# A layer with three token mixers on eight cores: another order of light and heavy weight steps, and one more buffer

**Profile.** One profiled execution on the slowest core, in us unless ns is written; L12 is line 12 of the kernel. 1 busy time (PEld: TensorE's weight loads), 2 busy tenths in 40 slices (PEclk: granted clock), 3 DMA queues, 4 the chain that ended last, 5 costly groups with the idle time before them and its releaser, 6 DMA issues.

```text
span 858.6 us, 7196 instructions; the slowest of 8 cores (854.0 to 858.6 us)
## 1 busy us (share of the span) xinstructions
PE 694.9 (81%) x3098; PEld 291.0 (34%) x3098; DVE 146.1 (17%) x244; ACT 134.3 (16%) x216; POOL 8.8 (1%) x20
## 2 busy tenths in 40 slices
PE   4899999999999999999996666656666666666665
PEld 3555554455555455455331111111111111111111
DVE  4851277231402213210100000000000000000000
ACT  5741222231423323110100000000000000000000
POOL 0000000120000000000000000000000000000000
PEclk9999999999999999999999999999999999999999
DMA  8998679687999999999999999999999999999996
GB/s 277 341 347 275 232 249 282 211 284 233 324 292 315 310 315 308 342 346 346 329 344 343 347 326 345 348 347 329 341 345 345 332 342 345 343 340 336 343 344 231
DMA packets 37902, 272.09 MB, mean 317 GB/s; under 512 B 4336, under 2 KB 4336, under 8 KB 5104
## 3 DMA queue, kind: packets, MB, share of 16 engines
q1 hardware_dynamic: 37872, 271.65, 94.0%
HBM read 271.11 MB, written 0.52 MB: 316 GB/s over the span
## 4 chain that ended last, share of the span: by engine, by line
DMA 50%; PE 47%; ACT 1%; SPq 1%; issue 0%; DVE 0%
DMA raw<-w 50%; PE banks L743 21%; PE banks L787 4%; PE banks L774 4%; PE banks L788 3%; PE banks L789 3%; PE banks L775 3%; PE banks L776 3%; PE banks L749 1%; PE banks L736 1%; ACT xc L829 1%; PE banks L644 0%; PE banks L657 0%; PE banks L683 0%; PE banks L665 0%; PE banks L636 0%
## 5 line engine op out<-in xcount | busy, mean ns | idle before, releaser
L743 PE MATMUL banks<-raw,f_st 128*64 128x512 f32 x512 | 125.3, 610 | 70.8 <-DMA raw<-w 68.8
L743 PE MATMUL banks<-raw,h2T 128*64 128x512 f32 x512 | 124.0, 604 | 69.3 <-DMA raw<-w 59.1
L743 PE MATMUL banks<-raw,own 128*64 128x512 f32 x576 | 137.3, 606 | 0.0
L743 PEld LDWEIGHTS banks<-raw,f_st 128*64 128x64 f32 x512 | 31.4, 137 | 163.2 <-DMA raw<-w 122.8
L743 PEld LDWEIGHTS banks<-raw,h2T 128*64 128x64 f32 x512 | 31.7, 136 | 156.4 <-DMA raw<-w 103.5
L1065 DVE TENSOR_TENSOR w_lo<-raw,w_hi 128x512 fp32r<-128x512 f32 (+1 forms) x68 | 45.4, 673 | 173.9 <-ACT w_hi L839 173.5
L743 PEld LDWEIGHTS banks<-raw,own 128*64 128x64 f32 x576 | 36.8, 136 | 72.7 <-issue 72.6
L787 PE MATMUL banks<-w_hi,all_hi 128*128 128x512 f32 x128 | 55.0, 429 | 3.6 <-ACT k_g L946 3.6
L774 PE MATMUL banks<-all_hi,w_hi 128*128 128x512 f32 x128 | 53.2, 416 | 0.0
L839 ACT ACTIVATE w_hi<-raw 128x512 fp32r<-128x512 f32 (+1 forms) x68 | 40.7, 611 | 64.2 <-PE banks L789 34.6
L788 PE MATMUL banks<-w_hi,all_lo 128*128 128x512 f32 x128 | 50.4, 394 | 0.0
(11 more groups left out here) (187 smaller groups left out, 421.2 us busy)
## 6 DMA issues: line engine op xcount, KB each, us to landing
raw<-w SPq DMA_DIRECT2D x252, 1024.0 KB, 32.4
xc<-xT SPq DMA_DIRECT2D x4, 1024.0 KB, 14.7
cst<-cst SPq DMA_DIRECT2D x1, 937.0 KB, 22.3
own<-xoT SPq DMA_DIRECT2D x1, 640.0 KB, 20.9
raw<-w SPq DMA_DIRECT2D x1, 512.0 KB, 5.4
x_res<-xres SPq DMA_DIRECT2D x1, 512.0 KB, 23.1
out<-y SPq DMA_DIRECT2D x2, 256.0 KB, 15.6
cst<-cst SPq DMA_DIRECT2D x1, 8.0 KB, 1.8
```

The lines of the kernel that those rows point to most:

```text
L743: mm = pe.matmul(acc[T * half:T * half + T, :], stationary(name, k), block_of[:, GC * s + S * half:GC * s + S * half + S], start=k == 0, s ...
```

**Old kernel.**

- time, median of 3 runs: 861.46 us (861.33 to 862.37)
- profiled execution: time, span of its slowest core: 860.41 us, 858.6 us
- spans of the eight cores: 854.0 to 858.6 us
- PE busy over the span: 694.9 us (81%)
- DVE, ACT busy: 146.1 us (17%), 134.3 us (16%)
- DMA: 272.09 MB, mean 317 GB/s
- chain that ended last: DMA 50%, PE 47%

**Task.**

```python
D_MODEL, SEQ, CHUNK, ATTN_HEADS, HEAD_DIM, IDX_HEADS, IDX_DIM, TOPK = 2048, 512, 64, 8, 128, 8, 64, 128
h = rmsnorm(x, norm1)
proj = h @ w_in                      # 2048 x 11336, float32
u_pool, c_b, c_c, c_x, q, k, v, qi, ki, wi, gate_logits = split(proj)
a = multiscale_pool(u_pool, pool_w, pool_scale)        # trailing windows 2, 4, 8, 16
bconv = c_b * causal_conv3(c_c * c_x, conv_w)
# indexer: score[t,s] = sum_h wi[t,h] relu(qi[t,h] . ki[s]); the best 128 chunk-causal keys of each row
c = softmax_over_picked(rmsnorm(q) @ rmsnorm(k).T) @ v
g = sigmoid(gate_logits)             # 3 x 2048 for each row
merged = g0 * (a @ w_pool_out) + g1 * (bconv @ w_conv_out) + g2 * (c @ w_attn_out)
x = x + merged @ w_o
h2 = rmsnorm(x, norm2)
x = x + square(relu(h2 @ w_ff1)) @ w_ff2               # 2048 x 8192 x 2048
```

**Patch.** The light units of the whole projection and mixer stage go into one list. The heavy steps are the first sixteen value steps, then the keys of heads 1 to 7; they are taken two at a time, each pair followed by four light steps. The sixteen steps of the second half of the values come last, with no light step among them. One more buffer is placed over score, work, mask and nat, free once the last probabilities are turned; x_res and mT move from there to the place of the split weights, and x_res is loaded behind the unit that waits for the last value step. Key 0 accumulates in bank 7 and no longer in bank 3, the early halo columns use the alternating banks 4 and 5, and bank 3 joins the spare banks of the key stage.

```diff
--- before.py
+++ after.py
@@ -74,19 +74,15 @@
 
     slots = [s for pair in zip(row("ki", 0), row("k", 0)) for s in pair]
     values = [[("vals", g, k // QUARTERS, k % QUARTERS) for k in range(KT)] for g in range(GROUPS_V)]
-    light = steps(("idx", 0), KH) + steps(("q", 0), KH)
-    for heavy, unit in zip(values[0], light):
-        slots += [heavy, unit]
-    light = steps(("halo", 0), KH) + steps(("halo", 1), KH // 2)
+    light = steps(("idx", 0), KH) + steps(("q", 0), KH) + steps(("halo", 0), KH) + steps(("halo", 1), KH // 2)
     for name in (("gate", 0), ("pool", 0), ("gate", 1), ("pool", 1), ("gate", 2), ("conv", 0),
                  ("gate", 3), ("conv", 1), ("gate", 4), ("gate", 5)):
         light += steps(name, KH if name[0] == "gate" else PW // P // 2)
-    heavy = [s for h in range(1, HEADS) for s in row("k", h)] + values[1]
-    done = 0
-    for n, h in enumerate(heavy):
-        until = -(-(n + 1) * len(light) // len(heavy))
-        slots += light[done:until] + [h]
-        done = until
+    heavy = values[0] + [s for h in range(1, HEADS) for s in row("k", h)]
+    while heavy:
+        slots += heavy[:2] + light[:4]
+        heavy, light = heavy[2:], light[4:]
+    slots += values[1]
     attn = [steps(("attn", h), KH // 2) for h in range(2)]
     slots += attn[0][:2] + attn[1][:2] + attn[0][2:] + attn[1][2:]
     for h in range(2):
@@ -291,7 +287,7 @@
     for n in range(-1, NS):
         s = SLOTS[n]
         if n >= 0 and s[0] == "rows" and s[3] == 0:
-            take(s[1:3], 5 if s[1] == "ki" else 3 if s[2] == 0 else s[2] % 2, n)
+            take(s[1:3], 5 if s[1] == "ki" else 7 if s[2] == 0 else s[2] % 2, n)
         elif n >= 0 and s[0] == "vals" and s[2:] == (0, 0):
             for b in range(KB):
                 take(("v", s[1], b), b, n)
@@ -299,11 +295,12 @@
             take(s[1], acc, n)
             acc = 9 - acc
             if s[1][0] == "halo":
-                take(("early", s[1][1]), 3, n)
+                take(("early", s[1][1]), acc, n)
+                acc = 9 - acc
         if n > VALUE_END[1]:
             spare = (0, 1, 2, 3, 6, 7)
         elif HEAVY[FIRST_K] <= n < VALUE_AT[1, 0] - 12:
-            spare = (2, 6, 7)
+            spare = (2, 3, 6, 7)
         else:
             spare = (6, 7)
         for step in PE_AFTER.get(n, []):
@@ -317,14 +314,16 @@
 
 LOADS = [("unit", 0), ("x", 0), ("unit", 1), ("x", 1), ("x", 2), ("x", 3), ("own", 0), ("cst", 0)]
 LOADS += [("unit", u) for u in range(2, NU)]
-RAWS, KEY_RAWS, X_RAWS = 9, 2, KT // 2
+RAWS, KEY_RAWS, MASK_RAWS, X_RAWS = 9, 2, 1, KT // 2
+EARLY_RAWS = RAWS + KEY_RAWS + MASK_RAWS
 
 
 def ring():
 
     free = [(-1.0, b, None) for b in range(RAWS)]
     free += [(LOGITS_AT + 1.0, RAWS + b, ("keys", 0)) for b in range(KEY_RAWS)]
-    free += [(VALUE_AT[1, 2 * i + 1] + 0.0, RAWS + KEY_RAWS + i, ("values", 2 * i + 1)) for i in range(X_RAWS)]
+    free += [(LOGITS_AT + 5.0, RAWS + KEY_RAWS, ("mask", 0))]
+    free += [(VALUE_AT[1, 2 * i + 1] + 0.0, EARLY_RAWS + i, ("values", 2 * i + 1)) for i in range(X_RAWS)]
     count, out = {}, {}
     for load in LOADS:
         if load[0] != "unit":
@@ -384,6 +383,8 @@
         w_hi = [at(f"w_hi{i}", [P, S], F32R) for i in range(PARTS)]
         w_lo = [at(f"w_lo{i}", [P, S], F32R) for i in range(PARTS)]
         f_st = at("f_st", [P, FF // P, T], F32, B)
+        x_res = at("x_res", [P, 2, S], F32, B)
+        mT = at("mT", [P, KT, T], F32, B + 4 * KBY)
 
         A = region(64)
         all_hi = [at(f"all_hi{k}", [P, S], F32R, A + 4 * KBY * k) for k in range(KT)]
@@ -418,8 +419,6 @@
         score, work, mask, nat = [at(n, [P, S], F32, E4 + 2 * KBY * i)
                                   for i, n in enumerate(("score", "work", "mask", "nat"))]
         probs = [score, work]
-        x_res = at("x_res", [P, 2, S], F32, E4)
-        mT = at("mT", [P, KT, T], F32, E4 + 4 * KBY)
 
         xc = [at(f"xc{c}", [P, 4, S], F32, e) for c, e in enumerate((E3, E2, E1, E4))]
 
@@ -430,7 +429,8 @@
                                    for i, n in enumerate(("k_ms", "k_r", "k_nt", "r_row2"))]
         own_sq = at("own_sq", [P, KT, TH], F32, E5 + 8 * KBY)
         raw += [at(f"raw{RAWS + i}", [P, UNIT], F32, E5 + 8 * KBY * i) for i in range(KEY_RAWS)]
-        raw += [at(f"raw{RAWS + KEY_RAWS + i}", [P, UNIT], F32, A + 8 * KBY * i) for i in range(X_RAWS)]
+        raw += [at(f"raw{RAWS + KEY_RAWS}", [P, UNIT], F32, E4)]
+        raw += [at(f"raw{EARLY_RAWS + i}", [P, UNIT], F32, A + 8 * KBY * i) for i in range(X_RAWS)]
 
         E6 = region(5)
         own = at("own", [P, KT, TH], F32, E6)
@@ -529,6 +529,8 @@
                     kind, i = before
                     if kind == "keys":
                         sp.wait_ge(logit_ready, PAIRS)
+                    elif kind == "mask":
+                        await_small(sp, ("prob_turn", PAIRS - 1))
                     elif kind == "values":
                         await_slot(sp, VALUE_AT[1, i])
                     elif UNITS[i][0] == "cols":
@@ -548,8 +550,7 @@
                     sp.dma_start(cst[:, C_HEAD:], cst_dram[:, C_HEAD:]).then_inc(cst_landed, 16)
                 else:
                     load_unit(i)
-                    if i == UNIT_AT[unit_of(SLOTS[VALUE_END[1]])]:
-                        await_small(sp, ("prob_turn", PAIRS - 1))
+                    if RING["unit", i][2] == ("values", KT - 1):
                         sp.dma_start(x_res[:], xres).then_inc(res_landed, 16)
 
             for n in range(2):
```

**Outcome.** Faster: a run takes 3.2% less time than it did.

The changed kernel takes 834.67 us (median of four, 832.06 to 836.23) against 861.91 us for the kernel before on the same chip: ratio 0.968, 95% interval 0.9654 to 0.9707, some 27 us faster. The profiled spans of the slowest core are 832.5 and 858.6 us. In some executions the cores of one die run slower and the time is some per cent longer; every ratio, median and difference here leaves these out.

What follows compares the result with a forecast made beforehand. TensorE bounds the kernel up to the last value step, then the weight stream at about 343 GB/s. Gains of 27 us (units ahead) and 3.6 us (key 0), sum 31, less 3, give 28 us: 833 us, 80% range 824 to 846.

Steps and rivals of the forecast that it cites:

- The form of the sum: The end is the moment of the last value step plus what is not loaded by then, over 343 GB/s.
- units ahead: At the last value step, 17 or 18 weight units loaded but unused, nine more than before: 27 us gained.
- the second term: At the first value product, key 0 in another bank removes the wait of 3.6 us ahead of it.
- the deduction: In the weight stream, 3 us taken off the gain for buffers that come free too late.
- without a gap before the last value step: In the kernel before, TensorE was claimed to have no gap up to the last value step at 408.0 us.
- the stream's loss up to that step: Before the last value step, the old kernel's weight stream lost some 53 us against full rate, mostly in slices 4 to 17.
- Key 0 in another bank: Ahead of the first value product, the new bank was claimed to remove a wait, gaining 3.6 us.
- The counter-case: Final sixteen heavy steps starve on splits, or a late buffer blocks the queue: 2 us a step, 864 us; slower 0.04.

**Why the prediction was right, and where its steps missed.**

**The main cause.** The forecast was 833 us (824 to 846), from the time of the last value step plus what is still to be loaded then, at 343 GB/s; 834.67 us came out. The cause of the gain is the order of the steps. With the new order alone (no late buffer, key 0 in its old bank) the kernel takes 0.9651 of the kernel before, and the changed kernel beside it 0.970; with the late buffer, the new bank and the old order it takes 0.9944. The form of the sum held to the microsecond: the last value step moved from 408.0 to 402.9 us, the bytes landed by then rose from 120.8 to 128.0 MB, and 5.1 us + 7.2 MB / 343 GB/s is 26.1 us, the difference of the spans (858.6 and 832.5 us). The terms fit less well than the total. The prediction had 27 us for units ahead and 3.6 us for the last value step, less 3 us for buffers that come free too late; measured are 21.0 and 5.1 us. The first missed by 6 us; that 833 us came out so near is partly luck, as the deduction and the second term made up for 4.5 of them. TensorE was not without a gap before the last value step, as the prediction began: in the kernel before it waited 11.2 us for the first activations and 3.6 us ahead of the first value product. And the stream's loss up to that step was 55.6 us at 343 GB/s, not 53; no term hangs on that.

**Which half of the order.** The light units, a whole MiB for 1.8 us of TensorE, must be used up ahead of the last sixteen value steps. With that half alone the kernel takes 0.9753; with groups of two heavy and four light steps in the first sixteen value steps alone it takes 0.9934, no better than with the old order. Both together, with all else the same, give 0.968 to 0.970. The late half alone keeps the stream at 338 GB/s from 220 to 320 us; with the early groups alone and light units spread to the end it ran at 276 and 267 GB/s there, as the buffers were full (the queue waited 88.5 of these 100 us for one), and TensorE was at 100% all the same. Before the change this stretch ran at 308 to 310 GB/s. The early groups alone take light units away from that stretch, so what they win early is lost there. On top of the late half they are worth more than the 5.8 us that they show: they bring the wait for kiT (the indexer's keys) and the slow clock behind it, which the late half alone has on no core. Where that wait is gone too, by the fold of the indexer's keys three slots later, both halves together give 0.9571, 0.018 or some 16 us below the late half alone.

**Units ahead, missed by two.** The prediction took 17 or 18 units ahead (landed and not yet used) at the last value step, nine more than before, for 27 us. By then 111.5 MB had been used (16.5 units of heavy work, 84 light ones, 5.5 MiB of x and constants, 0.3 MB of instructions), so 128.0 MB landed leave 15.7 units ahead, seven more and 21 us. This is the term that was mis-sized. At the first product of the last sixteen value steps (356.2 us) 113.5 MB had landed and 107.3 MB were used, 5.9 units ahead. The 46.7 us to the last step brought 14.5 MB (311 GB/s) and used 4.2. At 343 GB/s they would have brought 16.0 MB and left some 17 units ahead: the count needs a full stream in that stretch, and it had one only in part.

What it is not is the loss from 80 to 170 us, where the stream runs at 274 and 276 GB/s and loses 18 us, with the small work of the indexer in it and the wait for kiT and a slow clock just ahead of it. With the fold moved the stream runs at 336 GB/s from 80 to 120 us and the last value step comes at 396.5 us, yet 128.2 MB have landed by then; in the second run of the changed kernel it comes at 405.5 us, with 128.2 MB. So a loss in that stretch moves the last value step and leaves the units ahead as they are.

From 370 to 390 us the stream has a dip, to 285 GB/s on the slowest core and 279 to 317 GB/s on all eight. The queue waits there for value units that hold their buffers until their last piece is split. Its row for 340 to 403 us in the changed kernel:

```profile
SPq L541 <- DVE w_lo L1066: 30.9, 4, 9.5
```

That wait alone does not make the dip: in the second run of the same kernel, on another chip, it is 30.9 us too, and the stream runs at 323 to 338 GB/s in this stretch. What else it takes is not shown.

**Last value step, right for other reasons.** The prediction moved it by 3.6 us, for the wait at the first value product that the new bank of key 0 takes away. It moved by 5.1 us, as the sum of larger terms of both signs. Against it worked a wait of 4.0 us for kiT, some 4 us of slow clock behind that, 1.1 us at the first product of the second half of the values, and 1.9 us more at the start (13.1 us for all_lo where it was 11.2). For it worked the 3.6 us, and 1.7 us of slow clock behind that wait, which the prediction left out. The slowest core of the kernel before (window, TensorE busy, granted clock, DMA share, GB/s):

```profile
40.00:50.00 10.00, 9.50 (x44) 0.83 1.01 347
```

A second term that the prediction did not have is the number of changes between heavy and light steps. TensorE's timeline of the changed kernel (start, us), one change and then a stretch without any:

```profile
341.63 7.09 PE L744 MATMUL banks<-raw,own 128*64 128x512 f32 x32
348.65 0.50 PE L775 MATMUL banks<-all_hi,w_hi 128*128 128x512 f32 x1
348.98 0.40 PE L776 MATMUL banks<-all_lo,w_hi 128*128 128x512 f32 x1
349.22 0.39 PE L777 MATMUL banks<-all_hi,w_lo 128*128 128x512 f32 x1
...
352.18 0.39 PE L775 MATMUL banks<-all_hi,w_hi 128*128 128x512 f32 x1
352.40 0.39 PE L776 MATMUL banks<-all_lo,w_hi 128*128 128x512 f32 x1
352.63 0.39 PE L777 MATMUL banks<-all_hi,w_lo 128*128 128x512 f32 x1
```

Products start 0.22 to 0.23 us apart within a heavy stretch and 0.33 us apart right behind a light step. A heavy step by itself took 2.95 us (281.62 to 284.57 us in the kernel before); twelve products at 0.2275 us are 2.73 us. The old order has 60 stretches of heavy steps up to the last value step, the new one 22. 38 times 0.22 us is 8.4 us, and four light steps in a row at 1.755 us each in place of 1.81 us by itself add up to 2 us. That makes 15.7 us for it and 11.0 us against, 4.7 us of the 5.1 measured. TensorE's busy time fell from 694.9 to 682.5 us. Two pairs of runs go with the count, at 0.22 + 0.055 us a change. The order with early groups only (52 stretches) ends its last value step 9.5 us later in the mean of the cores than the full order without the late buffer (413.2 and 403.7 us), where 30 more changes are 8.3 us; both have the wait for kiT. The order with the late half only (44 stretches) ends it 8.2 us later than the full order with the fold moved (403.2 and 395.0 us), where 22 more are 6.1 us; neither has that wait. No run changed the number of changes alone, so that they are the cause of this term is argued and not shown. The Trainium skill, TensorEngine Tiling (Array Packing), Key Properties, says that a change of tiling mode drains TensorE; heavy steps use 128x128 and light ones 128x64 here, and the longer first distance agrees.

**Key 0 in another bank, wrong sign.** The prediction booked a gain of 3.6 us. In the old order, that and the buffer are worth 4 to 5 us (0.9944, 863.8 against 868.3). In the new order it costs: with key 0 back in its old bank and no late buffer the kernel is 4.5 us faster on the same chip, and with key 0 alone put back it is at 0.9648, where no late buffer alone is at 0.969. TensorE has to wait for kiT anyway, since with light steps early it reaches the fold of the indexer's keys sooner, while VectorE is no sooner. Without the wait at key 0, all of the idle time comes in one piece of up to 5.2 us, and the clock falls behind it. With the fold three slots later both are gone and the kernel takes 0.9571.

**The late buffer, no effect.** Without it the ratio is 0.969 against 0.968. At the last value step the queue had issued one unit less (120 transfers of weights, not 121), but 128.0 MB had landed in both: the twentieth unit was issued and not yet there.

**The counter-case.** The strongest way to the slow side was that sixteen heavy steps in a row starve on ScalarE's and VectorE's splits at 2 us a step. It did not come: TensorE shows one wait of 1.1 us in that stretch, at its first product, and four of the steps took 11.11 us (362.20 to 373.31 us), 2.78 us each.

**What to carry to other kernels.**

With a stage bound by an engine ahead of one bound by the weight stream, count the bytes landed by the end of the first stage; the total moves with that count and with the end of the stage, and an engine at 100% says nothing of either. Put the steps that need many bytes for little engine time as early as the buffers allow, and end the stage with those that need few, so that the buffers they free are filled ahead. When an order moves a step earlier, look at which other engine has to deliver for it: a wait taken away can join another, and here one gap of 3.3 to 5.2 us cost more than two shorter ones, by the clock behind it.

**What was not expected of the hardware.**

- The granted clock fell to 0.50 behind one wait of TensorE in the middle of full work: idle for 4.0 us, then 1.2 GHz for 10 us. Waits of 3.3 to 5.2 us were each followed by a slow stretch, on all eight cores of the changed kernel's second run. With the fold moved, no wait and no fall. Shorter waits varied by core: with the order alone one of 2.6 us brought a mean of 0.83 over 40 to 50 us on one core and none on another, and in the kernel before one of 2.1 us brought 0.83 on one core, where 3.2 us on another brought nothing. On one core of the changed kernel 1.6 us of waiting, with 64 very small products from 65.3 to 67.8 us behind it, was enough: the clock was at 0.50 from 68 to 72 us. The Trainium skill, TensorE: Matmul & The Clock Gate, Part 1, says that "activity releases the throttle"; the return to 1.00 while TensorE works on agrees with that, and the fall behind the gap too.
- At the change from 128x64 to 128x128 products the first two start 0.33 us apart, where they are otherwise 0.23 us apart.
- Chips differ in the rate of the weight stream: behind the last value step the slices have a mean of 341 to 342 GB/s on the first and 336 to 339 GB/s on the others, and the kernel before took 861.9 us on the first against 868.3 to 871.8 us.
